# Decode states as moving operands in 32-column tiles, with round 6's convolutions and the opening's transposes moved

### What does this kernel compute?

```python
# per head and request, S is the 128x128 state, k, q, v, beta, g of this token
S   = exp(g) * S
u   = beta * (v - k @ S)          # needs k @ S of the old state
o   = q @ S + (q . k) * u         # needs q @ S of the old state
S   = S + outer(k, u)
```

```python
qkv, buf = causal_dwconv(x, buf, w, b)      # y = w0*x[t-3] + w1*x[t-2] + w2*x[t-1] + w3*x[t] + b
r = sigmoid(xb @ w_a + b_a); i = sigmoid(xb @ w_x + b_x)
h = scan(exp(-8*r*softplus(-lam)), mult * (i * x))
```

### What does the change do?

1. In rounds 1 to 4 the products of the sample tokens' k and q with the 16 states of the round are computed with the operands swapped. Before, each state was the stationary operand (128 columns) and k and q were two moving columns. Now k and q are the first two columns of a zeroed 32-column stationary operand (kept in u), the state is the moving operand (128 columns), and the results of four states go to four 32-partition strips. ScalarE copies the bank to XM and TensorE transposes it back with four transposes. The products stand at hp 8 and 9 (eight each) and no longer at hp 7 to 10 (four each).
2. In round 6 the two convolutions of group C stand at pos 12 and 14 of VectorE, after the mixer's piece, and no longer at pos 4 and 8, ahead of it; the copies behind them stand at pos 13 and 15 of ScalarE.
3. The transposes of input tiles 4 to 15 each stand one step later (hp 0, 2, 4 and not before the round, hp 0, 2); four matmuls on ones stand where the first four were.
4. In the mixer of group A the sum over eight level products is three additions (512, 256 and 128 elements) and no longer one reduction. One table load of ScalarE is dropped from its first position.

```diff
+        kq_st = u[:, :, :].rearrange("p a (c i) -> p (a c) i", i=32)
 # TensorE, mixer of B
-                if 7 <= hp <= 10:
-                    if hp == 7:
+                if hp in (8, 9):
+                    if hp == 8:
                         pe.wait_ge(mx["ld"], 32 * n + 32)
                         pe.wait_ge(mx["tm"], 3 * n + 3)
-                    for x in range(4 * hp - 28, 4 * hp - 24):
-                        last = pe.matmul(ps[:, 7, 2 * x:2 * x + 2], Ss[:, x, :],
-                                         nrm[:, :, x // 8, L + x % 8], start=True, stop=True)
-                    if hp == 10:
-                        last.then_inc(mx["ks"], 1)
+                        pe.wait_ge(mx["kp"], 2 * n + 2)
+                    for x in range(8 * hp - 64, 8 * hp - 56):
+                        c = 32 * (x % 4)
+                        last = pe.matmul(ps[c:c + 32, 7, P * (x // 4):P * (x // 4) + P], kq_st[:, x, :], Ss[:, x, :],
+                                         start=True, stop=True)
+                    if hp == 9:
+                        last.then_inc(mx["kw"], 1)
                 if hp == 11:
+                    pe.wait_ge(mx["kc"], n + 1)
+                    for g in range(4):
+                        last = pe.transpose(ps[:, 7, g * P:g * P + P], XM[:, g, :], ident)
+                    last.then_inc(mx["ks"], 1)
                     pe.wait_ge(mx["qkp"], n + 1)
 # TensorE, opening
-                if hp in (0, 2):
-                    turn_input(2 + hp // 2)
+                if hp in (0, 2, 4):
+                    turn_input(1 + hp // 2)
             turn_first()
-            turn_input(1)
+            keep_busy(4, 0, 2)
             pe.wait_ge(xn_lo, 4)
 # ScalarE
+                if pos == 5:
+                    act.wait_ge(mx["kw"], n + 1)
+                    A(XM, quad(7)).then_inc(mx["kc"], 1)
-                    ln_exp_tables()
                     A(nrm[:, 1], qkv[:, 1], ACT.Abs).then_inc(a_["ln"], 1)
-                    if kind == "c" and pos in (6, 10):
-                        free_qkv(r, q - 1)
-                        silu_conv(12 + q - 1, q - 1, ACT.Copy)
                     mixer(pos)
+                    if kind == "c" and pos in (13, 15):
+                        i = (pos - 13) // 2
+                        free_qkv(r, i)
+                        silu_conv(12 + i, i, ACT.Copy)
 # VectorE
                 if pos == 0:
+                    dve.memset(u[:, :, :], 0.0).then_inc(mx["kp"], 1)
                 if pos == 3:
+                    dve.wait_ge(mx["kp"], 2 * n + 1)
+                    dve.tensor_copy(kq_st[:, :, 0:2].rearrange("p (j b) m -> p j b m", j=2),
+                                    nrm[:, :, :, L:T].rearrange("p m j b -> p j b m")).then_inc(mx["kp"], 1)
-                    dve.tensor_reduce(attT[:, x, :], prod.rearrange("p l t -> p t l"), AX.X, ALU.add)\
-                        .then_inc(a_["rd"], 1)
+                    tt(prod[:, 0:4], prod[:, 0:4], prod[:, 4:8], add).then_inc(a_["rs"], 1)
+                    tt(prod[:, 0:2], prod[:, 0:2], prod[:, 2:4], add).then_inc(a_["rs"], 1)
+                    tt(attT[:, x, :], prod[:, 0], prod[:, 1], add).then_inc(a_["rd"], 1)
-                    if kind == "c" and pos in (4, 8):
-                        chained[0] = CV * (q - 1)
-                        convolve(12 + q - 1, (q - 1) % 2, 12 * CV, params[:, C_BIAS + 2 * (q - 1):C_BIAS + 2 * q])
                     mixer(pos)
+                    if kind == "c" and pos in (12, 14):
+                        i = (pos - 12) // 2
+                        chained[0] = CV * i
+                        convolve(12 + i, i, 12 * CV, params[:, C_BIAS + 2 * i:C_BIAS + 2 * i + 2])
```

More of the change, by code:

```diff
@@ L291, in hybrid_layer @@
             "oc",
+            "kp",
+            "kw",
+            "kc",
             "ks",
@@ L333, in hybrid_layer @@
             "rd",
+            "rs",
             "vs",
@@ L793, in b_step @@
                 if hp == 11:
+                    pe.wait_ge(mx["kc"], n + 1)
+                    for g in range(4):
+                        last = pe.transpose(ps[:, 7, g * P:g * P + P], XM[:, g, :], ident)
+                    last.then_inc(mx["ks"], 1)
                     pe.wait_ge(mx["qkp"], n + 1)
-                    pe.matmul(ps[:, 7, 32:48], ones[:, :], small[:, 0, :], start=True, stop=True).then_inc(mx["qk"], 1)
+                    pe.matmul(ps[:, 7, 2:18], ones[:, :], small[:, 0, :], start=True, stop=True).then_inc(mx["qk"], 1)
                 if 12 <= hp <= 23:
@@ L1811, in b_step @@
                     dve.wait_ge(mx["qk"], n + 1)
-                    kq = ps[:, 7, 0:32].rearrange("p (x two) -> p x two", two=2)
+                    kq = ps[:, 7, :].rearrange("p (x i) -> p x i", i=32)
                     n5 = 6 * n
@@ L1815, in b_step @@
                     tt(small[:, 4, :], kq[:, :, 0], spair[:, 0, :], mul).then_inc(mx["us"], 1)
-                    dve.tensor_copy(small[:, 5, :], ps[:, 7, 32:48]).then_inc(mx["us"], 1)
+                    dve.tensor_copy(small[:, 5, :], ps[:, 7, 2:18]).then_inc(mx["us"], 1)
                     dve.wait_ge(mx["us"], n5 + 1)
@@ L1969, in a_step @@
                             .then_inc(a_["pr"], 1)
-                    dve.wait_ge(a_["pr"], 8 * k + 2 * x + 2)
-                    dve.tensor_reduce(attT[:, x, :], prod.rearrange("p l t -> p t l"), AX.X, ALU.add)\
-                        .then_inc(a_["rd"], 1)
+                    c = 4 * k + x
+                    dve.wait_ge(a_["pr"], 2 * c + 2)
+                    tt(prod[:, 0:4], prod[:, 0:4], prod[:, 4:8], add).then_inc(a_["rs"], 1)
+                    dve.wait_ge(a_["rs"], 2 * c + 1)
+                    tt(prod[:, 0:2], prod[:, 0:2], prod[:, 2:4], add).then_inc(a_["rs"], 1)
+                    dve.wait_ge(a_["rs"], 2 * c + 2)
+                    tt(attT[:, x, :], prod[:, 0], prod[:, 1], add).then_inc(a_["rd"], 1)
                 if pos == 13:
```

### Where does the old version spend its time?

How to read it: one execution, slowest core, us unless ns; L and a number is a source line. 1 busy time by engine, 2 the same in 40 slices (tenths; PEclk the granted TensorE clock), 3 DMA queues, 4 the chain that set the end, 5 groups by cost and what they waited for, 6 DMA issues and landing times.

```text
span 1402.9 us, 27846 instructions
## 1 busy us (share of the span) xinstructions
PE 1380.7 (98%) x11299; PEld 1356.7 (97%) x11299; DVE 839.1 (60%) x1137; ACT 688.8 (49%) x960; POOL 74.6 (5%) x154
## 2 busy tenths in 40 slices
PE   8999999999999899999999999999999999999998
PEld 6999999999999899999999999999999999999998
DVE  6778686866596957566655555555555544444443
ACT  6545656565565665555444444444444433343333
POOL 4010101010201000200000000000000000000000
PEclk9999999999999999999999999999999999999999
DMA  6453636363556455544655555555555555555552
GB/s 222 135 172 100 198 92 199 106 186 109 174 154 179 121 154 179 186 134 153 211 180 180 181 179 183 180 181 180 183 181 182 180 181 181 180 180 180 181 180 77
DMA packets 225253, 234.07 MB, mean 167 GB/s; under 512 B 10443, under 2 KB 220526, under 8 KB 224900
## 3 DMA queue, kind: packets, MB, share of 16 engines
q1 hardware_dynamic: 220500, 218.86, 50.0%
q0 software_dynamic: 4672, 14.04, 3.6%
HBM read 223.45 MB, written 9.65 MB: 166 GB/s over the span
## 4 chain that ended last, share of the span: by engine, by line
PE 89%; DVE 6%; ACT 2%; issue 2%; DMA 1%; SPq 0%; DVEq 0%; ACTq 0%
PE ps L626 26%; PE ps L627 26%; PE ps L628 26%; PE ps L805 1%; PE ps L913 1%; DVE w_lo L1602 1%; PE ps L821 1%; DVE conv L1748 1%; DVE TT L1836 1%; ACT w_hi L1147 1%; DVE rs L1849 1%; DMA xtok<-in_x_prompt_dram 1%; PE ps L755 1%; PE ps L745 1%; PE ps L1096 0%
## 5 line engine op out<-in xcount | busy, mean ns | idle before, releaser
L1602 DVE TENSOR_TENSOR w_lo<-raw,w_hi 128x1024 fp32r<-128x1024 f32 x408 | 500.1, 1227 | 438.0 <-ACT w_hi L1147 436.2
L1147 ACT ACTIVATE w_hi<-raw 128x1024 fp32r<-128x1024 f32 x408 | 432.1, 1061 | 572.3 <-PE ps L628 570.9
L626 PE MATMUL ps<-act_hi,w_hi 128*128 128x264 f32 x2296 | 666.2, 290 | 0.3 <-DVE xT L1662 0.3
L627 PE MATMUL ps<-act_lo,w_hi 128*128 128x264 f32 x2296 | 653.1, 284 | 0.0
L628 PE MATMUL ps<-act_hi,w_lo 128*128 128x264 f32 x2296 | 652.2, 284 | 0.0
L627 PEld LDWEIGHTS ps<-act_lo,w_hi 128*128 128x128 f32 x2296 | 434.5, 189 | 1.5
L626 PEld LDWEIGHTS ps<-act_hi,w_hi 128*128 128x128 f32 x2296 | 434.2, 189 | 1.8 <-DVE xT L1662 0.4
L628 PEld LDWEIGHTS ps<-act_hi,w_lo 128*128 128x128 f32 x2296 | 433.1, 189 | 0.0
L627 PE MATMUL ps<-hid_lo,w_hi 128*128 128x264 f32 x696 | 197.9, 284 | 0.0
L626 PE MATMUL ps<-hid_hi,w_hi 128*128 128x264 f32 x696 | 197.7, 284 | 0.0
L628 PE MATMUL ps<-hid_hi,w_lo 128*128 128x264 f32 x696 | 197.6, 284 | 0.0
(11 more groups left out here) (365 smaller groups left out, 1125.5 us busy)
## 6 DMA issues: line engine op xcount, KB each, us to landing
raw<-in_w_in_dram SPq DMA_DIRECT2D x112, 512.0 KB, 3.6
raw<-in_w_gate_dram SPq DMA_DIRECT2D x88, 512.0 KB, 3.5
raw<-in_w_up_dram SPq DMA_DIRECT2D x88, 512.0 KB, 3.5
raw<-in_w_down_dram SPq DMA_DIRECT2D x88, 512.0 KB, 3.5
raw<-in_w_out_dram SPq DMA_DIRECT2D x32, 512.0 KB, 3.6
out_dram<-Ss POOLq DMA_DIRECT2D x12, 512.0 KB, 5.0
Ss<-in_state_gdn_dram POOLq DMA_DIRECT2D x8, 512.0 KB, 6.4
xtok<-in_x_prompt_dram SPq DMA_DIRECT2D x2, 1024.0 KB, 6.0
```

What stands on the lines that cost most here:

```text
L626: pe.matmul(out, wh, x_hi[:, kk], start=(kk == begin), stop=False)
L627: pe.matmul(out, wh, x_lo[:, kk], start=False, stop=False)
L1147: return act.activation(out, in_, f, **kw)
L1602: tt(w_lo[:, slot], raw[:, slot], w_hi[:, slot].bitcast(F32), sub).then_inc(lo_done, 1)
```

### How long did it take before?

| | before |
|---|---|
| median of 3 runs | 1403.34 us (1401.23 to 1404.80) |
| profiled execution, its own time | 1404.58 us |
| its span | 1402.9 us |
| TensorE matmul busy | 1380.7 us (98%) |
| VectorE busy | 839.1 us (60%) |
| ScalarE busy | 688.8 us (49%) |
| share of the chain that ended last | TensorE 89%, VectorE 6%, ScalarE 2% |
| granted TensorE clock | 0.995 of full speed |

### What was predicted before the run?

The prediction took TensorE to bound the kernel, its matmuls busy 98% of the span. Decode products, round 6, its end and the opening summed as 1403.3 - 3.5 - 6.9 + 2 + 1 = 1396 us, range 1390 to 1402.

### Did it help?

The kernel needs nearly the same time, 0.29% less.

The changed kernel takes 1399.74 us (median of 10 runs, 1398.05 to 1401.57) against 1404.61 us for the kernel before, timed beside it (median of 10, 1401.23 to 1408.97): 4.9 us less, a ratio of 0.9971 with a 95% interval of 0.9961 to 0.9980. The prediction had named a gain of 7.3 us.

What follows compares the result with a forecast made beforehand.

Steps and rivals of the forecast that it cites:

- the shorter decode products: Sample tokens' products with the states in rounds 1 to 4, operands swapped: about -3.5 us, weighted by the chance of overlap.
- the opening: Before round 1: the 0.85 us wait goes, but the fourth chunk's split stands behind transposes about 2.4 us later; +1 us.
- The overlap of the strips: Decode products, rounds 1 to 4: four column strips work side by side, perhaps 0.6 to 0.9 us a group; chance 0.6.
- the four rounds gain about 7 us, less those 1.4: Decode products, rounds 1 to 4: gain if strips overlap, less 1.4 us for four added transposes per round.
- the forecast's counter-case: Strips run serially, zeroing and copy delay the solve, moved convolutions cost 6 us behind round 6: 1405 us; no own chance.
- Round 6: Without convolutions ahead of the mixer's piece, TensorE's waits of 3.5, 2.1 and 1.3 us vanish: -6.9 us.
- The 2 us at the end of the round: End of round 6: moved convolutions, 4 us each, come back where last norm and gate products wait for VectorE; +2 us.
- The cheaper sums: Mixer sums in round 6: named as helping the waits vanish, within the -6.9 us, with no size of their own.

### Why was the prediction right in its direction and wrong in its terms?

The main cause of the measured gain of 4.9 us is the move of round 6's two convolutions behind the mixer's piece: with them alone put back the kernel took 1403.98 us, a ratio of 1.000 (0.9991 to 1.001) to the kernel before. The other parts of the change cancel one another within what the runs resolve. The gain stayed below the 7.3 us forecast because the shorter decode products brought nothing in three of their four rounds and the opening lost 2.0 us in place of 1. That it came as near as it did is luck: in the profiled executions the decode products were forecast 4.6 us too well and the opening 1.0 us too well, rounds 5 and 6 1.4 us too badly and the stretch behind round 6 1.9 us too badly.

**The overlap of the strips** (the products of four states running side by side) was given a chance of 0.6, with 0.6 to 0.9 us for a group of 16 records (eight states). It is real, and a little stronger: 0.58 us a group. With all results sent to one strip a group took 1.86 us, so four strips side by side are 3.2 times faster. The Trainium skill, page "TensorEngine Tiling (Array Packing)", section "Performance Considerations", lists this swap of stationary and streaming operand with 4x column tiling; the traces agree in direction, with 3.2 times here.

**The step that failed: "the four rounds gain about 7 us, less those 1.4".** The forecast took every microsecond saved on TensorE as a microsecond saved, because TensorE is busy 98% of the span. TensorE's own work did shrink by 2.1 us a round, as round 4 shows, more than was forecast. But in rounds 1 to 3 a second chain ends at the same place, the triangular solve's product after half chunk 14 of the round (hp 14): from TensorE's Gram products at hp 6 it takes VectorE 19.5 us (chunk splits, the convolution of the next mixer's first group, decode arithmetic, factor of the solve, and one wait of 1.9 us for ScalarE that ends before the decode products start) until hp 14 can run, and that is 19.5 us before and after the change. So the forecast's counter-case, in which the added zeroing and copy delay the solve, is not what happened: the chain did not grow, it only did not shrink. The kernel before already waited there, up to 0.5 us at a time and 2.8 us in twelve waits, so there was no slack to give: the wait at hp 14 became 1.9 to 2.1 us. Round 4 has no such convolution, and there the gain arrived. Cutting that convolution to 8 columns in rounds 1 to 3 removed the wait and brought the kernel to 1391.99 us, 7.8 us under the changed kernel. With the decode products alone put back it took 1400.54 us, which its runs do not tell from 1399.74. A slip in the sum adds to it: a chance of 0.6 of 7 - 1.4 = 5.6 us and of 0.4 of losing 1.4 us come to -2.8 us, not -3.5.

**A second loss was not in the sum at all: the clock behind a wait.** After waits of about 2 us the granted clock fell from its full 2.4 GHz to 1.2 GHz for a spell in some cases and not in others, at 1.7 us each; in the changed kernel's profile this hit rounds 2 and 3. So the decode products, forecast at -3.5 us, came to +1.1 us in the profile (0.0, +1.6, +1.6 and -2.1 us by round).

**Round 6** was forecast as -6.9 us of vanished waits and +2 us at its end. The waits for the update's operand (3.5 us) and for the masked products (1.3 us) vanished, and came back at 2.7 and 1.4 us with the convolutions put back; that for the level factors did not vanish, it went from 2.1 us in one round to 1.7 and 1.8 us in two. The 2.1 us had stood in round 5, where the moved convolutions do not run, so the move could not remove them. What made rounds 5 and 6 gain 8.3 us all the same were the spells at half clock behind the old waits, 5.2 us, which a list of waits does not show. With the convolutions alone put back, 4.5 of the 8.3 us are lost. Of the others about 0.8 us in round 5 belong to the table load of ScalarE that the change drops (the first level product starts 31.9 us behind the output norm in place of 32.7, whatever other part is put back), which the forecast left out of its sum; this load was not put back alone. The 2 us at the end of the round were wrong: the stretch behind round 6 took 910.5 us against 910.4, so the moved convolutions fit under TensorE's work there. The cheaper sums were named as a help; with the one reduction put back the kernel took 1400.87 us, with the same waits, so no help of theirs is shown.

**The opening** was forecast at +1 us and came to +2.0 us in the profile. The mechanism was the one named, the fourth chunk's split behind the later transposes (a wait of 1.54 us); the size missed that 2.1 us of transposes, which had stood in a wait, now stand in TensorE's way. With the opening alone put back the kernel took 1396.69 us, 3.0 us less than the changed kernel, and its profiled execution has as many spells at half clock, so the loss is not the clock's.

### What carries over to other kernels?

Before work is taken off the busiest engine, look at the next engine's chain to the same meeting point: many short waits at one place (here twelve, of at most 0.5 us) mean that two engines arrive together, and a gain on one of them then turns into a wait on the other. Price a wait with what follows it: here the spells at half clock, where they fell behind waits of 2 to 3.5 us, cost 1.7 to 3.4 us, about as much again. Moving work off the path of a wait (the two convolutions, 4.2 us) was worth more than making the busiest engine's small products almost three times faster (0.58 us in place of 1.62 us for eight states).

### What did the runs show of the hardware?

- Products with a 32-column stationary operand and 128 moving columns, sent in turn to four 32-partition strips, took 36 ns a record (0.58 us for 16, two to an f32 product); to one strip, 116 ns (1.86 us). In round 1 the group of four strips starts 0.21 us behind the product ahead of it, and the second product behind it 0.22 us after the first, where products of a chunk start 0.12 us apart: about 0.1 us at each edge.
- Waits of 1.9 to 2.1 us in rounds 1 to 3 were followed by half clock in two of three cases (rounds 2 and 3) in the changed kernel, in one of three with the old opening (round 3), in two of three with the old convolutions (rounds 1 and 3) and in two of three with the old reduction (rounds 2 and 3): seven of twelve. In the four kernels whose waits there are at most 0.5 us, none of these rounds has a spell. A wait of 1.8 us in round 6 was followed by one in three of six kernels. What decides which of them are hit is not shown. The Trainium skill, page "TensorE: Matmul & The Clock Gate", section "Part 1: The HAM clock gate (the "warmup" mystery)", says that the clock depends on how busy the engine has been lately; the traces agree, with 0.69 of full clock over the 4 us behind the wait of 2.12 us.
